# Output projection by channel tiles, and bf16 matmuls in the pauses of the gated blocks

**Trace summary.** One profiled execution on the slowest core, in us unless ns is written; L12 is line 12 of the kernel. 1 busy time (PEld: TensorE's weight loads), 2 busy tenths in 40 slices (PEclk: granted clock), 3 DMA queues, 4 the chain that ended last, 5 costly groups with the idle time before them and its releaser, 6 DMA issues.

```text
span 1424.4 us, 26076 instructions
## 1 busy us (share of the span) xinstructions
PE 1382.8 (97%) x10800; PEld 1331.5 (93%) x10800; DVE 738.4 (52%) x1026; ACT 493.2 (35%) x796; POOL 71.2 (5%) x99
## 2 busy tenths in 40 slices
PE   6999999999999999999999999988999999999998
PEld 5999877779999999999998999977999999999998
DVE  6684568465544334334335889886454434334322
ACT  4321556333333223123123534536343313213111
POOL 5100100001100000000011000000200000000000
PEclk9999999669999999999999999999999999999999
DMA  5423300312232222222221111001322232222321
GB/s 166 153 89 98 124 21 2 123 38 61 88 89 89 89 89 89 89 89 89 89 89 33 60 58 59 30 30 37 89 88 90 88 90 83 95 89 75 103 69 54
DMA packets 104652, 112.96 MB, mean 79 GB/s; under 512 B 3343, under 2 KB 102266, under 8 KB 104315
## 3 DMA queue, kind: packets, MB, share of 16 engines
q1 hardware_dynamic: 102459, 101.43, 22.6%
q0 software_dynamic: 2048, 10.36, 2.1%
q10 hardware_dynamic: 64, 0.02, 0.0%
HBM read 104.58 MB, written 7.21 MB: 78 GB/s over the span
## 4 chain that ended last, share of the span: by engine, by line
PE 88%; DVE 7%; ACT 3%; issue 1%; DMA 1%; POOL 0%; SPq 0%; ACTq 0%; DVEq 0%; POOLq 0%
PE ps L936 71%; PE ps L1249 4%; PE ps L1037 4%; PE ps L921 2%; PE ps L1144 2%; DVE rstd L1436 1%; PE ps L1054 1%; PE ps L1087 1%; PE ps L1071 1%; PE ps L1161 1%; DVE w_l L1342 1%; ACT xn L858 1%; DMA x_rows<-in_x_sample 1%; DVE x_l L1371 1%; ACT w_h L542 1%
## 5 line engine op out<-in xcount | busy, mean ns | idle before, releaser
L936 PE MATMUL ps<-x_h,w_h 128*128 128x272 f32 x1280 | 268.9, 292 | 9.2 <-DVE x_l L1371 7.2
L1342 DVE TENSOR_TENSOR w_l<-w_raw,w_h 128x2048 fp32r<-128x2048 f32 x92 | 211.7, 2302 | 107.0 <-ACT w_h L542 106.9
L936 PE MATMUL ps<-x_l,w_h 128*128 128x272 f32 x1280 | 265.3, 289 | 0.0
L936 PE MATMUL ps<-x_h,w_l 128*128 128x272 f32 x1280 | 264.4, 288 | 0.0
L542 ACT ACTIVATE w_h<-w_raw 128x2048 fp32r<-128x2048 f32 x92 | 175.3, 1905 | 237.4 <-PE ps L936 237.4
L936 PEld LDWEIGHTS ps<-x_h,w_h 128*128 128x128 f32 x1280 | 201.9, 189 | 14.1 <-DVE x_l L1371 9.4
L936 PE MATMUL ps<-xf_l,w_h 128*128 128x272 f32 x1024 | 211.8, 288 | 0.0
L936 PE MATMUL ps<-xf_h,w_h 128*128 128x272 f32 x1024 | 211.1, 288 | 0.0
L936 PE MATMUL ps<-xf_h,w_l 128*128 128x272 f32 x1024 | 210.7, 287 | 0.0
L936 PEld LDWEIGHTS ps<-x_h,w_l 128*128 128x128 f32 x1280 | 202.0, 189 | 0.0
L936 PEld LDWEIGHTS ps<-x_l,w_h 128*128 128x128 f32 x1280 | 201.1, 189 | 0.0
(11 more groups left out here) (242 smaller groups left out, 1663.3 us busy)
## 6 DMA issues: line engine op xcount, KB each, us to landing
w_raw<-in_w_ffn_up SPq DMA_DIRECT2D x32, 1024.0 KB, 5.7
w_raw<-in_w_ffn_down SPq DMA_DIRECT2D x32, 1024.0 KB, 5.2
w_raw<-in_w_in_ab SPq DMA_DIRECT2D x12, 1024.0 KB, 5.2
w_raw<-in_c_w_pw SPq DMA_DIRECT2D x12, 1024.0 KB, 5.2
w_raw<-in_w_out_ab SPq DMA_DIRECT2D x4, 1024.0 KB, 5.7
resid_scratch<-resid POOLq DMA_DIRECT2D x1, 2176.0 KB, 8.1
resid<-resid_scratch POOLq DMA_DIRECT2D x1, 2176.0 KB, 8.9
x_rows<-in_x_prompt SPq DMA_DIRECT2D x4, 512.0 KB, 5.9
```

The costliest lines, as they stand in the source:

```text
L936: ins = pe.matmul(ps[:, 2 * m + t, 0:HALF], a[s][:, k, w], b[:, k, t * HALF:(t + 1) * HALF], start=(k == 0 and q == 0), stop=(k == KT - 1 ...
L1342: dve.tensor_tensor(w_l[s][:], w_raw[:, s], w_h[s][:].bitcast(F32), ALU.subtract).then_inc(w_lo, 1)
```

**Old kernel.**

| what | value |
|---|---|
| median of the timed runs | 1430.37 us |
| the profiled execution's own time | 1426.12 us |
| its span in the profile | 1424.4 us |
| TensorE matmul, busy | 1382.8 us (97%) |
| VectorE, busy | 738.4 us (52%) |
| ScalarE, busy | 493.2 us (35%) |
| TensorE's share of the chain that ended last | 88% |
| mean granted TensorE clock | 0.978 |

**Task.**

```python
def gla_chunk(S, inp):
    q, k, v, la = inp
    b = jnp.cumsum(la, axis=1)
    diff = b[:, :, None] - b[:, None, :]
    decay = jnp.exp(jnp.where(causal[None, :, :, None, None], diff, -jnp.inf))
    attn = jnp.einsum('bihd,bjhd,bijhd->bhij', q, k, decay)
    o = jnp.einsum('bhij,bjhv->bihv', attn, v) + jnp.einsum('bihd,bhdv->bihv', q * jnp.exp(b), S)
    b_last = b[:, -1]
    S_new = jnp.exp(b_last)[..., None] * S + jnp.einsum(
        'bjhd,bjhv->bhdv', k * jnp.exp(b_last[:, None] - b), v)
    return S_new, o

def ab_merge(oa, ob, gb, onorm_g, w_out):
    B, T = oa.shape[:2]
    ob = rms_norm(ob.astype(gb.dtype), onorm_g) * jax.nn.silu(gb)
    cat = jnp.concatenate([oa.reshape(B, T, WA), ob.reshape(B, T, VB).astype(oa.dtype)], axis=-1)
    return cat @ w_out
```

**Patch.** In the gated blocks six bf16 matmuls are put ahead of each block's wait for its picked pairs, and 24 between the transposes of the decayed keys and the wait for their copies. The transposes of the second pair of heads go to other banks, and the last of them waits for the first copy. The 36 bf16 matmuls ahead of the spreading are gone. The first unit of the output projection goes through the eight input tiles once and feeds both of its output tiles at each; the spreading now stands between its fourth and fifth input tile. A square root of one element per partition is put ahead of the split of the projection's first weights on ScalarE.

```diff
     def kd_bank(n):
-        return 6 - 2 * n
+        return 6 - n
+
+    def kd_last(n):
+        return ps[0:DEC, 7, n * P:(n + 1) * P]
...
-            act.activation(kd_rows[0:DEC, TT, n * P:(n + 1) * P], ps[0:DEC, src + 1, 0:P], ACT.Copy)\
+            act.activation(kd_rows[0:DEC, TT, n * P:(n + 1) * P], kd_last(n), ACT.Copy)\
                 .then_inc(kd_rows_ready, 1)
...
         square_ob(2)
         square_ob(3)
+
+        act.activation(no_use[:], eps[:], ACT.Sqrt)
         act.wait_ge(pairs_done, 20)
         split_hi(U_OUT, 0, 0)
...
+        def together(u0, s, xh, xl, ready):
+
+            pe.wait_ge(w_lo, u0 + s + 1)
+            for m in range(2):
+                pe.wait_ge(slot_free[m], tile0(u0 + s) // 2)
+            for k in range(KT):
+                ready(k)
+                for m in range(2):
+                    w = slice(m * P, (m + 1) * P)
+                    for q, (a, b) in enumerate(((w_h, xh), (w_h, xl), (w_l, xh))):
+                        for t in range(2):
+                            ins = pe.matmul(ps[:, 2 * m + t, 0:HALF], a[s][:, k, w], b[:, k, t * HALF:(t + 1) * HALF],
+                                            start=(k == 0 and q == 0), stop=(k == KT - 1 and q == 2))
+                    if k == KT - 1:
+                        ins.then_inc(gemm_done, 1)
...
                           vb_rows[0:M, c, h * DVB:(h + 1) * DVB], start=True, stop=True).then_inc(kv_done, 1)
+            if d:
+                pe.wait_ge(ob_ready, 2 * d - 1)
+            keep_clock(6, 4)
             pe.wait_ge(picked, 2 * d + 2)
...
-                dst = ps[0:M, kd_bank(n), c * P:(c + 1) * P] if c < TT else ps[0:M, kd_bank(n) + 1, 0:P]
+                dst = ps[0:M, kd_bank(n), c * P:(c + 1) * P] if c < TT else kd_last(n)
+                if n and c == TT:
+                    pe.wait_ge(kd_rows_ready, 1)
                 ins = pe.transpose(dst, kd[:, n, frames(c)], ident[:])
             ins.then_inc(kd_T, 1)
+        keep_clock(24, 4)
         pe.wait_ge(kd_rows_ready, 2)
...
         ins.then_inc(ob_ms, 1)
-        keep_clock(36, 0)
-        pe.wait_ge(ob_rstd, 1)
-        for h in range(HB):
-            if h >= 2:
-                pe.wait_ge(ob_cat, h - 1)
-            mean_of(sum_ps(1 - h % 2), rstd, pick_row[:, h, :]).then_inc(ob_spread, 1)
-        project(U_OUT, 4, x_h, x_l, X_CAT)
+
+        def concat(k):
+            if k == 4:
+                pe.wait_ge(ob_rstd, 1)
+                for h in range(HB):
+                    if h >= 2:
+                        pe.wait_ge(ob_cat, h - 1)
+                    mean_of(sum_ps(1 - h % 2), rstd, pick_row[:, h, :]).then_inc(ob_spread, 1)
+            pe.wait_ge(xl_ready, X_CAT + k + 1)
+
+        together(U_OUT, 0, x_h, x_l, concat)
+        unit(U_OUT, 0, 1, x_h, x_l)
+        with pe.Fori(1, 2) as i:
+            for s in range(2):
+                unit(U_OUT, i, s, x_h, x_l)
```

More of the change, by code:

```diff
@@ L128, in hybrid_kernel @@
     small = sb(ctx, "small", [P, 16])
+    no_use = sb(ctx, "no_use", [P, 1])
     with ExitStack() as over:
```

**Predicted.** The prediction took TensorE, at half its clock through nearly all gated blocks, to set the stretch's time. About 12 us from the blocks and net 3 from the projection, less 0.5, made about 14 off 1430.4: 1416 us, range 1409 to 1435.

**Effect.** Run time went down by 1.0%.

The kernel with the change takes 1411.18 us in the median of four executions, against 1430.22 us for the kernel before (1430.1 to 1431.0 us); the ratio is 0.9899 with a 95% interval of 0.9876 to 0.9923. Three of the four lie between 1409.8 and 1411.9 us with a mean granted clock of 0.994 or 0.995, the fourth at 1423.5 us with 0.984. The profiled execution is one of the three: 1410.41 us, span 1408.7 us, 15.7 us under the span of before. The kernel before is not always at 1430 either: 19 and 24 executions in two later series had medians of 1427.03 and 1427.89 us. So the gain is 16 to 19 us where the clock holds.

A forecast was written before the change was run, and what follows sets the result against it.

The forecast's parts named there:

- the fills keep TensorE's clock at the full level: Gated blocks: 24 fills in the idle stretch and 6 a block hold the clock, about 12 us over nine blocks.
- A full block: Gated blocks: 3.1 us of work, 0.7 of fill and 0.3 of waits, about 4.1 us instead of 6.2.
- either the clock holds, or all is lost and the kernel is slower: Gated blocks: about 14 us off if the clock holds; otherwise 1440 us, or about 1434; slower 0.24.
- The rival: Gated blocks: fills don't hold the clock, Silu may leave a new idle stretch; 1440 or about 1434 us; slower 0.24.
- The rival's price for a fill at half the clock: Gated blocks: about 60 fills at 0.23 us each lie on the path, 14 us against 3 gained.
- attention's half fills the wait for the reciprocal: Output projection: 48 matmuls run during the wait for the reciprocal and the spreading, 5.7 us off the path; net gain 3.
- the table load: Output projection: the early Sqrt puts it ahead of the weights' split, about 1.3 us on the path.
- the stall behind the first unit: Output projection: both tiles end together, so the second unit waits about 1 us for their eviction.
- one transpose that waits for a copy: Transposes ahead of the second pair block: they now wait for one copy, 0.5 us.

**Why the prediction was right in its main term, and where it missed.**

The forecast was 1416 us (1409 to 1435) and the time is 1411.18 us. In short, the kernel got faster because added matmuls keep TensorE's clock at 2.4 GHz where it ran at 1.2, which takes 11.4 us off the gated blocks; the rest is a net 1.1 us from the projection's new order and 4.4 us that nobody forecast.

**Main cause.** Step: the fills keep TensorE's clock at the full level through the ten gated blocks, for about 12 us. Right. Before, TensorE had 47.0 of the blocks' 57.0 us on the chain of waits, and its granted clock was 0.50 (1.2 GHz) from 256.5 to 311 us, having fallen while TensorE was idle for 2.2 us ahead of the second pair products; after, it is 1.00 (2.4 GHz) up to the last output, and the blocks take 45.6 us. With the fills alone and the old projection they take 45.6 us too, with the new projection alone 56.9. The moved banks don't do it: with them and the six fills a block, but without the 24 ahead, the clock fell at the same place and the blocks took 63.0 us. A full block takes 3.8 us where 4.1 were forecast and 6.2 were measured before. What the forecast didn't say is that TensorE sets the time less than before: it has 29.1 of the 45.6 us, and ahead of the last pair products the chain now runs over ScalarE and VectorE for 4.8 us.

**Held or not is drawn in each execution.** Step: either the clock holds, or all is lost and the kernel is slower. The second half missed. The rival (fills that don't hold the clock, 1440 us, or 1434 if it falls after the first blocks) had the right place, the wait of TensorE for the Silu on ScalarE, but not the form. One of four executions with the change took 1423.5 us at a mean clock of 0.984, three about 1410 at 0.995; with the fills alone it was five of ten. Without the sixes the trace shows the clock fall at just that wait, and all five executions have 0.982 to 0.984. With the Silu left out, none of four lost the 12 us. Even a lost execution wasn't slower than before: 1423.5 us here, 1423.4 to 1428.3 us with the fills alone. The rival's price for a fill at half the clock was right (0.23 us; with the 24 fills left out, six took 1.39 us), but it lay on the path in six blocks and not in all. In the trace of that kernel the blocks took 6.0 us more than before, and the unforecast 4.4 us of the faster tiles and 1.3 net of the projection took most of it back. That the Silu's wait is where each lost execution loses its clock is inferred: no lost execution with both fills was profiled. Two things stand for it. The trace without the sixes, at half the clock for 37.5 us behind that wait, has the mean clock of the lost executions (0.984). And without the 24 the clock fell in that wait with the same idle times, 1.3 us and 1.4 us around eight short matmuls, with which it held in the change and with the fills alone.

The Trainium skill, in "TensorE: Matmul & The Clock Gate", section "What's actually happening", says that the point at which the clock turns isn't tied to the kernel's start and so differs from run to run of the same kernel. The runs agree: executions of one kernel fall in two groups by mean clock (with the fills alone five at 0.994 or 0.995, five at 0.981 to 0.987), and with the same 2.22 us of idling the clock fell at 256.5 us in the kernel before, but only 3.0 us behind the idling with eight more fills further on.

**The projection.** Step: attention's half fills the wait for the reciprocal, a net 3 us with the table load and the stall behind the first unit (its terms, 5.7 less 1.3 less 1, give 3.4). The mechanism was right and a term was missing. The stretch to the first unit's end became 2.4 us shorter and the following one 1.3 us longer, 1.1 us net. With the 36 fills gone, and the table load of 1.28 us ahead of the weights' split, TensorE stands idle from 303.1 to 306.0 us; the clock falls, and the 48 matmuls take 7.76 us where 5.7 were forecast. The held clock has a part in it: with the new projection alone TensorE came to this place at half the clock and so later, was idle for 1.42 us only, and the clock didn't fall behind it. There the 48 took 6.25 us and the stretch 23.95 us, 3.9 less than before and 2.7 net: the forecast size. The stall was forecast at 1 us and the stretch that holds it grew by 1.3.

**The moved banks.** Step: 0.5 us for one transpose that waits for a copy. From TensorE's first wait behind the transposes to the second pair products it was 2.8 us before (254.07 to 256.82) and is 3.6 after (255.31 to 258.96), 0.9 us more: that transpose waits, and the 24 fills, 2.78 us, start only behind it. Small, and inside the 45.6 us.

**What the forecast didn't have.** The main loop's tiles take 5.97 us instead of 6.03 in the first feed-forward layer and in parts of the second layer's mixer, 3.28 + 0.43 + 0.68 = 4.4 us together, at a full clock and in code that the change doesn't touch. The kernel before with nothing but an unused tensor of one column has the largest part of this gain (2976 matmuls in 370.38 us instead of 373.67), and its median is 2.3 us lower, 1424.70 against 1427.03; the kernel before with eight more fills has not. Which tensor matters, and why the second feed-forward layer, with the same buffers, hardly feels it, stays open.

**Why the number came out near.** Partly by luck. The forecast took 14 us off 1430.4. Between the two profiled executions, 1426.1 and 1410.4 us, there are 15.7: 11.4 where 12 less 0.5 were forecast, 1.1 where it was 3, 4.4 where it was nothing, less 1.2 us by a fall of the clock at 146 us that is no part of the change. So an unforecast gain covers what the projection fell short. The rest of the 5 us under the forecast is the base: the four executions of the kernel before that stood beside the change were at 1430.2, later ones at 1427.0 and 1427.9 in the median.

**What to carry to other kernels.**

When an engine whose clock follows its activity sets the time, look for the first idle stretch behind which the clock falls, and price the small matmuls that fill it against everything that runs at half speed behind it: here 2.8 us of fill in front and 0.76 us a block bought 11.4 us, their own time already taken off. Then look for the next such stretch, one that the higher clock itself makes longer among them, and run the kernel ten times: as long as one is left, the median can be a draw between two times. Try each set of fills alone too: the change with the 24 in front but without the six a block took 1414.1 us, 3 us more than the whole. Before crediting a change with a gain in code that it doesn't touch, allocate its new tensor alone in the old kernel.

**What the runs showed of the hardware.**

- Ahead of the projection or its spreading, TensorE was idle for 2.90, 2.90 and 2.73 us in three traces (the change, the change without the 24 fills, the fills alone), and the clock fell each time; in the six others it was idle for 0.27 to 1.68 us there, and the clock stayed at 1.00. In these six the clock had come back from 0.50 shortly before, so the length of the idling isn't the only difference.
- Two idle times in the Silu's wait, 1.3 and 1.4 us around eight short matmuls, held the clock in two traces (the change and the fills alone) and lost it in a third (without the 24).
- A fall can come when TensorE is busy again. Behind the same 2.22 us of idling it came at 256.5 us, during the idling, in the kernel before, and 3.0 us after its end with eight more fills further on; in the change it came at 146.1 us, 2.8 us after idle times of 0.54, 0.35 and 0.86 us.
- Without the 24, the clock rose from 0.50 at 263 us, right behind six bf16 matmuls of a block, and then, after the next fall, not in the blocks from 274 to 310 us with the same six each, with TensorE recorded as busy nearly throughout.
- One unused column, allocated in front of other tensors, changed the pace of fp32 matmuls with 272 columns by 0.9%: 373.67 / 2976 = 125.6 ns against 370.38 / 2976 = 124.5 ns from one to the next, both at the full clock and each matmul with a weight load of its own. The Trainium skill, "TensorE: Matmul & The Clock Gate", section "Wait — 56ns, not 53.3ns?", has back-to-back matmuls start every N / 2.4 GHz plus about 2.5 ns, which for 272 columns would be an estimated 115.8 ns; both paces measured here are above it, and for this loop the measurement decides.
